# A mixture-of-experts decoder step: the second-layer weights move from SyncE's DMA queue to ScalarE's

### Which function is being tuned?

```python
def clamped_swiglu(h):
    x_glu = jnp.minimum(h[..., :D_FF], SWIGLU_LIMIT)
    x_lin = jnp.clip(h[..., D_FF:], -SWIGLU_LIMIT, SWIGLU_LIMIT)
    return x_glu * jax.nn.sigmoid(SWIGLU_ALPHA * x_glu) * (x_lin + 1.0)
...
    def run_block(args):
        tok, e = args
        h = x_pad[tok] @ w1[e] + b1[e]          # (.., 1024) @ (1024, 2048)
        return clamped_swiglu(h) @ w2[e] + b2[e]  # (.., 1024) @ (1024, 1024)
```

### What was edited?

SyncE keeps the w1 loads. ScalarE, which ran one loop over all blocks, now runs a loop over the experts with a loop over the blocks of each inside. After the last block of expert e, behind its copy of that block's result out of PSUM (which waits for the last use of w2), ScalarE issues the two w2 chunks of expert e+1 on its own DMA queue. The order written out for w2 of the last experts goes.

```diff
@@ SyncE
                     for c in range(4):
                         sp.wait_ge(w1_used[c], end)
                         load_w1(sp, u, 2 * i + u + 2, [c])
-                    for c in range(2):
-                        sp.wait_ge(w2_used[c], end)
-                        load_w2(sp, 2 * i + u + 1, [c])
-            for e in range(E - 4, E - 1):
+            for e in range(E - 4, E - 2):
                 end = sp.value_load(cnt_i[0:1, E + e + 1:E + e + 2], min_val=1, max_val=MAXB - 2)
                 if e < E - 2:
                     for c in range(2):
                         sp.wait_ge(w1_used[c], end)
                         load_w1(sp, e % 2, e + 2, [c])
-                if e == E - 3:
-                    for c in range(2):
-                        sp.wait_ge(w2_used[c], end)
-                        load_w2(sp, e + 1, [c])
                 if e < E - 2:
                     for c in range(2, 4):
                         sp.wait_ge(w1_used[c], end)
                         load_w1(sp, e % 2, e + 2, [c])
-                if e in (E - 4, E - 2):
-                    for c in range(2):
-                        sp.wait_ge(w2_used[c], end)
-                        load_w2(sp, e + 1, [c])
@@ ScalarE
-            total = act.value_load(cnt_i[0:1, 2 * E:2 * E + 1], min_val=E, max_val=MAXB - 2)
-            with act.Fori(0, total) as m:
+
+            def block_of(m):
                 act.wait_ge(g_ready, m + 1)
                 act.activation(sig, gate, ACT.Sigmoid, scale=ALPHA).then_inc(sig_ready, 1)
                 for c in range(2):
...
                 act.wait_ge(w2_used[1], m + 1)
                 act.copy(ysb, PS[:, MIX, :]).then_inc(y_ready, 1)
+
+            def expert(e):
+                nblk = act.value_load(cnt_i[0:1, bass.ds(e, 1)], min_val=1, max_val=XB + 1)
+                at = act.value_load(cnt_i[0:1, bass.ds(E + e, 1)], min_val=0, max_val=MAXB - 3)
+                with act.Fori(0, nblk) as b:
+                    block_of(at + b)
+
+            with act.Fori(0, E - 1) as e:
+                expert(e)
+                load_w2(act, e + 1)
+            expert(E - 1)
```

### Where does the old version spend its time?

One profiled execution on the slowest core, in us unless ns is written; L12 is line 12 of the kernel. 1 busy time (PEld: TensorE's weight loads), 2 busy tenths in 40 slices (PEclk: granted clock), 3 DMA queues, 4 the chain that ended last, 5 costly groups with the idle time before them and its releaser, 6 DMA issues.

```text
span 1193.9 us, 13476 instructions
## 1 busy us (share of the span) xinstructions
PE 1078.5 (90%) x4855; PEld 428.3 (36%) x4856; DVE 281.6 (24%) x648; ACT 184.7 (15%) x373; POOL 92.6 (8%) x133
## 2 busy tenths in 40 slices
PE   5983898999999999999999998899989998999996
PEld 4752445333333333333333333333333333333332
DVE  2997713411112111111111111111111111111112
ACT  3550611011111111111111111111111111111112
POOL 0690000000000000000000000000000000000000
PEclk9996888799999999999999999999999999999999
DMA  9800945199999996999999999999999999999981
GB/s 313 310 28 0 294 160 233 64 384 428 427 427 427 427 428 244 428 425 427 429 427 427 428 427 427 427 428 428 428 426 428 427 427 429 428 428 425 428 358 44
DMA packets 43979, 429.84 MB, mean 360 GB/s; under 512 B 6191, under 2 KB 13767, under 8 KB 19364
## 3 DMA queue, kind: packets, MB, share of 16 engines
q1 hardware_dynamic: 40492, 421.10, 84.9%
q0 software_dynamic: 3328, 8.17, 1.8%
q10 hardware_dynamic: 144, 0.38, 0.1%
HBM read 430.29 MB, written 4.62 MB: 364 GB/s over the span
## 4 chain that ended last, share of the span: by engine, by line
PE 48%; DMA 41%; DVE 8%; ACT 1%; issue 1%; SPq 0%; DVEq 0%; ACTq 0%
DMA W<-in_w_dram 41%; PE PS L926 16%; PE PS L947 15%; DVE WA L1017 3%; DVE WA L1014 3%; PE PS L811 3%; PE PS L649 2%; PE PS L918 2%; PE PS L682 1%; PE PS L645 1%; PE PS L638 1%; DMA WA<-in_state_conv_dram 1%; PE PS L620 1%; PE PS L632 1%; PE PS L867 1%
## 5 line engine op out<-in xcount | busy, mean ns | idle before, releaser
L947 PE MATMUL PS<-W,XT 128*64 128x512 f32 x1056 | 249.2, 615 | 51.4 <-DMA W<-in_w_dram 47.6
L926 PE MATMUL PS<-WB,X 128*64 128x512 f32 x1088 | 236.3, 592 | 0.0
L926 PE MATMUL PS<-WA,X 128*64 128x512 f32 x1024 | 222.4, 592 | 0.0
L1217 DVE TENSOR_SCALAR X<-PS 128x512 f32<-128x512 f32 x33 | 22.8, 691 | 607.1 <-PE PS L926 607.1
L947 PEld LDWEIGHTS PS<-W,XT 128*64 128x64 f32 x1056 | 74.7, 140 | 179.1 <-issue 122.9
L926 PEld LDWEIGHTS PS<-WB,X 128*64 128x64 f32 x1088 | 78.1, 137 | 155.3 <-issue 155.3
L926 PEld LDWEIGHTS PS<-WA,X 128*64 128x64 f32 x1024 | 73.5, 137 | 146.7 <-issue 146.7
L591 ACT ACTIVATE X<-X 128x512 f32<-128x512 f32 x33 | 20.8, 630 | 482.0 <-DVE X L1217 482.0
L1333 POOL COPY gcol<-stab 128x1 uint32 x33 | 6.0, 182 | 879.9 <-PE PS L638 879.9
L1204 DVE TENSOR_TENSOR X<-PS,par 128x512 f32<-128x512 f32 x34 | 23.5, 691 | 198.5 <-PE PS L638 198.5
L649 PE MATMUL PS<-XT 64*128 64x512 f32 x272 | 67.6, 615 | 0.0
(11 more groups left out here) (242 smaller groups left out, 657.8 us busy)
## 6 DMA issues: line engine op xcount, KB each, us to landing
WA<-in_w_dram SPq DMA_DIRECT2D x64, 2048.0 KB, 25.8
WB<-in_w_dram SPq DMA_DIRECT2D x64, 2048.0 KB, 25.2
W<-in_w_dram SPq DMA_DIRECT2D x64, 2048.0 KB, 24.7
WB<-in_w_in_dram SPq DMA_DIRECT2D x5, 1024.0 KB, 12.0
WB<-in_w_in_dram SPq DMA_DIRECT2D x1, 2048.0 KB, 14.7
W<-in_w_out_dram SPq DMA_DIRECT2D x1, 2048.0 KB, 18.4
W<-in_w_out_dram SPq DMA_DIRECT2D x2, 1024.0 KB, 9.8
h_rows<-M POOLq DMA_DIRECT2D x3, 512.0 KB, 7.5
```

The costliest lines, as they stand in the source:

```text
L926: last = mm(PS[64 * n:64 * n + 64, s, :], xTe[:, o:o + SLOTS], w1buf[u][:, c, q:q + 512], start=False, stop=(c == 3 and k == 1))
L947: last = mm(PS[64 * n:64 * n + 64, MIX, :], hT[:, s, h, :], w2buf[:, 4 * h + s, 512 * n:512 * n + 512], start=(s == 0 and h == 0), stop=(s ...
```

### How fast was the old version?

| what | value |
|---|---|
| time, median of 3 runs | 1197.25 us (1196.84 to 1197.47) |
| the profiled execution | 1195.7 us, span 1193.9 us |
| TensorE (PE) busy | 1078.5 us, 90% of the span |
| moved by DMA | 429.84 MB, mean 360 GB/s |
| L926 (w1) matmuls, idle time just before | 0.0 us |
| L947 (w2) matmuls, idle time just before | 51.4 us, of it 47.6 us ended by a weight load |
| L947 weight loads into TensorE (PEld), idle before, ended by a DMA | 101.6 us, 66 times |
| w1 and w2 loads, 2048 KB each, issue to landing | 24.7 to 25.8 us (median) |

### What did the forecast say?

The prediction took transfers at 427 GB/s to bound the expert phase. Its terms, 1159.4 - 4.9 + 15.1 = 1169.6 against 1181.3 us, gave 11.7 us less; keeping a little back, it forecast 1187 us, between 1181 and 1197 us.

### Faster or slower?

The kernel now needs 0.58% less time.

The kernel with the change takes 1190.52 us (median of 5 runs, 1189.54 to 1190.79) against 1197.25 us before: a ratio of 0.9942, 95% interval 0.993 to 0.9954, or 6.7 us less. The profiled execution took 1190.52 us (1195.7 us before), with a span of 1188.7 us; TensorE was busy for 1085.2 us (91%).

A forecast was written before the change was run, and what follows sets the result against it.

The forecast's parts named there:

- The prediction's sum: End of the expert phase: 1159.4 - 4.9 + 15.1 = 1169.6 us against 1181.3 us, 11.7 us less.
- The transfers set the pace, and TensorE waited for w2 without need: Expert phase: transfers run flat at 427 GB/s; TensorE waits almost only for w2, queued behind 8 MB of unneeded w1.
- The work behind the transfers falls to 15.1 us: End of the expert phase: with TensorE ahead, only what follows the last w1 quarter stays behind the transfers, 15.1 us.
- The hole at the two-block expert shrinks by 4.9 us, so the transfers end that much sooner: Between 430 and 470 us: without w2 waits w1 comes free sooner, and the 12.9 us hole shrinks by 4.9 us.
- the 20 us of the prediction: Loads of w2 on their own queue: at about half the rate, 4.2 MB land in some 20 us, just ahead of need.
- the 451.8 us predicted: Two-block expert: without the w2 waits its second block starts at 451.8 us instead of 456.6.
- Two streams might move less than one: Rival, all transfers: at 2% under 427 GB/s their 900 us grow by 18 us, kernel about 1204 us; slower 0.13.

### Why was the prediction right in direction and range, and where its sum failed?

The main cause: the change gains 6.7 us (1197.25 to 1190.52 us) because at the end of the expert phase TensorE is further ahead of the transfers. w2 no longer stands behind 8 MB of w1 that nobody needs yet, so the work that TensorE has left when the transfers end falls from 21.9 to 15.2 us (that end is reckoned as if the transfers kept their full rate to the last byte). The number of bytes, their rate (427 GB/s) and the transfers' idle time up to 1100 us (12.9 and 12.8 us) stay. The prediction's sum had 11.7 us: 6.8 from the work left, which came, and 4.9 from an earlier end of the transfers, which did not.

**The transfers set the pace, and TensorE waited for w2 without need: right.** The rate was 427 GB/s before and after. The wait for loads ahead of the w2 matmuls fell from 47.6 to 9.1 us, and 21.4 us of waiting for w1 came in. A wait moved within a phase that is bound by transfers gives nothing by itself. With ScalarE's queue used only for the first 16 of the 31 loads of w2, the kernel took 1198.22 us against 1198.41 us for the kernel before beside it. In that run TensorE waited away what it had got ahead as soon as the old order set in, 9.4 us of it in one wait. With ScalarE's queue used only for the last 15 loads, the kernel took 1190.07 us. What TensorE is ahead counts only if it is still ahead when the transfers end.

**The work behind the transfers falls to 15.1 us: right in size, not in its way.** It is 15.2 us. The prediction took it that TensorE would wait for the last w1 chunk of the last expert and have 15.1 us to do behind it. In the run the last wait is one expert earlier, until 1131.9 us; then 44.2 us of computing stand against 29.0 us of transfers, and 1.9 of the 44.2 come from matmuls at a lower clock behind that wait. That the two numbers agree is in part chance. The predicted way is seen in the run with only the last 15 loads on ScalarE's queue: there the last w1 chunk of the last expert ended the last wait, at 1158.8 us, and 15.4 us stood behind it.

**The hole at the two-block expert shrinks by 4.9 us, so the transfers end that much sooner: wrong.** The hole is the stretch from 430 to 470 us in which the transfers fall below 427 GB/s, while the one expert with two blocks holds its weights for longer. This is the term of the sum that failed: the hole shrank by 3.7 us, from 12.9 to 9.2, but 3.6 us of new idle time came up elsewhere, and the transfers' end by rate went from 1159.4 to 1160.9 us (the phase also began 1.9 us later). The term supposed that TensorE would run through the first experts without any wait for w2. The chain of the changed kernel shows what holds it up in them (start us, us, what):

```profile
263.82 1.72 PE PS L918 x8
...
310.14 3.65 PE PS L947 x16
...
314.47 3.61 PE PS L947 x16
...
318.39 0.35 ACTq L306
...
318.89 23.15 DMA W<-in_w_dram
...
342.08 3.68 PE PS L947 x16
...
346.57 23.01 DMA W<-in_w_dram
...
456.45 1.72 PE PS L918 x8
```

ScalarE waits for the last use of the second w2 chunk before it issues either. So the first chunk goes out at 318.39 us, 4.6 us after its own last use (313.79 us), and the second 0.8 us after the block's last matmul (318.08 to 318.89 us). The second lands 23 us later, not the 20 us of the prediction. A round, from this issue to the same of the next expert, is 346.57 - 318.89 = 27.7 us, where a block alone takes 27.1: some 0.6 us are lost in each. The two-block expert's second block started at 456.5 us instead of the 451.8 us predicted, as late as before (456.6 us). Of these 4.7 us, 2.8 are the five rounds that waited; the other 1.9 are a later start of the whole phase in this execution (its second block began at 263.8 us, that of before at 261.9), which moves the transfers as well. The hole still shrank, most of all at its start, where the transfers moved 414 GB/s instead of 350 from 430 to 455 us. But ScalarE issued the first w2 chunk of the loop at 264.2 us; SyncE had issued it at 257.8 us. The transfers fell to 387 GB/s from 250 to 270 us, which cost 1.9 us, and to 390 GB/s behind the two-block expert, 1.7 us.

That this lateness is the reason was tried. With each w2 chunk issued as soon as it was used for the last time, ahead of ScalarE's copy, the waits for w2 vanished and so did both new holes, and the old hole fell from 12.9 to 8.0 us, the 4.9 us of the prediction. The kernel took 1186.71 us, a ratio of 0.9901 to the kernel before where the change alone has 0.9942. There the last wait is for the last w1 chunk of the last expert, as the prediction had it, and 17.1 us stand behind it: the predicted 15.1, and 1.9 for a lower clock. So the predicted steps are those of this kernel rather than of the change; that its time also falls on the predicted 1187 us is in part luck, for the clock was not in the sum.

**Two streams might move less than one: did not happen.** 427 GB/s in both. The Trainium skill, "DMA: Bandwidth & Descriptors", section "Issuing engines are not separate DMA queues", says that DMAs from several issuing engines run on the same 16 DMA engines and interleave, and that only issue time is saved. With the first half of that the trace agrees: the rate is 427 GB/s before and after. By its rule alone the change would have left the time as it was; here the kernel took 6.7 us less, for what a second queue also changes is the order in which bytes arrive: w2 landed 14.6 us after its issue instead of 24.7.

**Not the second queue as such.** With everything on SyncE's queue and w2 put ahead of half of the w1 chunks from the middle of the experts on, the kernel took 1190.46 us, the same gain, with 15.2 us of work behind the transfers.

### What carries over to other kernels?

In a phase that is bound by transfers a wait that is taken away comes back at the next transfer; look at what the compute engine still has to do when the last byte lands, and order the loads so that this is small. A second DMA queue is one way to get a small urgent load past a large early one; changing the order on one queue does the same. An issue that waits behind other work of its engine can delay the refill of a single buffer in every round: here the two chunks went out 4.6 and 0.8 us after their last use, and each round with a wait lost 0.6 us. Issue each part as soon as its buffer is free.

### What was not expected of the hardware?

A second stream got somewhat less than half of the rate. In the early rounds, with the w1 queue busy beside it, the 4.2 MB of w2 took 23.1 us from the second issue to landing, an average of 4.2 MB / 23.1 us = 182 GB/s of 427, or 43%. No run here separates the latency in these 23.1 us, so it is not shown that the two streams shared the engines unevenly.

After a wait for w1 TensorE's clock was lower for a while, in two of the kernels here. In the kernel that issues w2 when free it waited 4.6 us for the last chunk; the granted clock of 1155 to 1165 us is 0.83 on average, so part of that stretch ran at the lower of its two levels, 1.2 instead of 2.4 GHz. The 16 matmuls behind the wait took 5.35 us, where 16 of the 64 in an unbroken run take 13.73/4 = 3.4 us. As this wait is the last one, these 1.9 us go to the end of the kernel. In the kernel with the change the 16 matmuls behind the last wait, of 4.5 us, took 5.35 us as well, with a granted clock of 0.75 from 1130 to 1135 us.
